# Thirteen searches in split blocks and one in plain blocks, in place of twelve and two

**Profiler page.** How to read it: one execution, slowest core, us unless ns; L and a number is a source line. 1 busy time by engine, 2 the same in 40 slices (tenths; PEclk the granted TensorE clock), 3 DMA queues, 4 the chain that set the end, 5 groups by cost and what they waited for, 6 DMA issues and landing times.

```text
span 2338.7 us, 44880 instructions
## 1 busy us (share of the span) xinstructions
PE 2298.6 (98%) x14762; PEld 2086.4 (89%) x14762; DVE 1685.8 (72%) x2692; ACT 1101.0 (47%) x1708; POOL 616.8 (26%) x416
## 2 busy tenths in 40 slices
PE   8999999999899989999999999999999999999997
PEld 8988899888898889999999999999888888888786
DVE  4444566655644575999999999997677767777557
ACT  4444555543343343445554555454444444444443
POOL 1000100000001000877877778664000000000200
PEclk9999999999999999999999999999999999999999
DMA  9788654566454656888888888887888887887974
GB/s 337 253 280 269 196 154 145 160 229 202 145 181 129 195 144 149 171 195 195 195 199 193 194 196 196 199 196 206 302 288 287 287 272 258 283 292 260 283 227 158
DMA packets 333564, 508.75 MB, mean 218 GB/s; under 512 B 69136, under 2 KB 216848, under 8 KB 325808
## 3 DMA queue, kind: packets, MB, share of 16 engines
q1 hardware_dynamic: 285856, 443.79, 62.7%
q0 software_dynamic: 46928, 63.22, 11.7%
q10 hardware_dynamic: 704, 0.75, 0.1%
HBM read 485.33 MB, written 21.23 MB: 217 GB/s over the span
## 4 chain that ended last, share of the span: by engine, by line
PE 96%; DVE 2%; DMA 2%; ACT 0%; issue 0%; DVEq 0%; POOL 0%; SPq 0%; ACTq 0%
PE ps L817 28%; PE ps L766 28%; PE ps L486 18%; PE ps L492 16%; PE ps L756 2%; DMA region<-in_peer_v_dram 1%; PE ps L676 1%; PE ps L701 1%; PE ps L467 1%; DMA region<-in_x_dram 0%; PE ps L513 0%; DMA weight_ring<-in_w_in_dram 0%; PE ps L738 0%; DVE split_ring L1391 0%; PE ps L599 0%
## 5 line engine op out<-in xcount | busy, mean ns | idle before, releaser
L1391 DVE TENSOR_TENSOR split_ring<-weight_ring,split_ring 128x1024 fp32r<-128x1024 f32 x288 | 351.4, 1228 | 318.3 <-ACT split_ring L904 310.1
L1320 POOL DMA_INDIRECT gates_scratch<-sb_gains x256 | 506.6, 1979 | 266.7 <-PE ps L738 111.1
L817 PE MATMUL ps<-parts,temp_parts 128*128 128x512 f32 x2232 | 526.8, 389 | 1.8 <-ACT parts L1172 1.8
L817 PEld LDWEIGHTS ps<-parts,temp_parts 128*128 128x128 f32 x2232 | 418.7, 188 | 89.8 <-ACT parts L1172 2.6
L766 PE MATMUL ps<-parts,u_hi 128*128 128x240 f32 x3904 | 477.1, 275 | 0.0
L904 ACT ACTIVATE split_ring<-weight_ring 128x1024 fp32r<-128x1024 f32 x288 | 302.6, 1058 | 340.9 <-PE ps L486 213.3
L766 PEld LDWEIGHTS ps<-parts,u_hi 128*128 128x128 f32 x3904 | 456.0, 188 | 0.0
L486 PE MATMUL ps<-split_ring,parts 128*128 128x512 f32 x1872 | 430.1, 390 | 0.6 <-DVE split_ring L1391 0.6
L486 PEld LDWEIGHTS ps<-split_ring,parts 128*128 128x128 f32 x1872 | 350.0, 188 | 73.7 <-DVE split_ring L1391 1.1
L1121 ACT ACTIVATE u_hi<-u_turned 128x1024 fp32r<-128x1024 f32 x244 | 259.0, 1062 | 316.7 <-DVE u_turned L1650 313.4
L1794 DVE TENSOR_TENSOR parts<-region,parts 128x512 fp32r<-128x512 f32 x372 | 245.4, 687 | 201.1 <-ACT parts L1172 201.1
(11 more groups left out here) (231 smaller groups left out, 1458.5 us busy)
## 6 DMA issues: line engine op xcount, KB each, us to landing
u_raw<-in_peer_u_dram SPq DMA_DIRECT2D x1024, 128.0 KB
region<-in_peer_v_dram SPq DMA_DIRECT2D x256, 512.0 KB, 4.9
weight_ring<-in_w_in_dram SPq DMA_DIRECT2D x96, 512.0 KB, 5.0
weight_ring<-in_w_mkv_dram SPq DMA_DIRECT2D x64, 512.0 KB, 3.7
gates_scratch<-temps POOLq DMA_DIRECT2D x16, 1024.0 KB, 7.1
weight_ring<-in_w_o_dram SPq DMA_DIRECT2D x32, 512.0 KB, 4.7
weight_ring<-in_w_mq_dram SPq DMA_DIRECT2D x32, 512.0 KB, 4.2
weight_ring<-in_w_mo_dram SPq DMA_DIRECT2D x32, 512.0 KB, 4.4
```

What stands on the lines that cost most here:

```text
L817: return nc.tensor.matmul(ps[:, 4 * t + q, :], e[:, t * P:(t + 1) * P], v[q], start=first and starts, stop=False, skip_group_check=True)
L1320: pool.indirect_dma_start(gates_by_one, bass.IndirectOffsetOnAxis(ap=idx_all[:, j:j + 1], axis=0), gate_all[:, j:j + 1], None, compute_op= ...
L1391: nc.vector.tensor_tensor(w_lo[j % SPLIT], raw[j % RAW], w_hi[j % SPLIT].bitcast(F32), ALU.subtract).then_inc(lo_ready, 1)
```

**Starting point.**

- median of three runs: 2341.33 us (2340.32 to 2341.51)
- the profiled execution: its time, its span: 2340.44 us, 2338.7 us
- busy TensorE, VectorE, ScalarE, GpSimd: 98%, 72%, 47%, 26% of the span
- chain of work that ended last: TensorE 96%; VectorE 2%; DMA 2%
- TensorE, VectorE busy from 969.3 to 1515.0 us (545.7 us): 545.70 us, 540.03 us
- indirect gate write, issue to landing: 2.6 / 4.9 / 13.6 us (least, median, most)
- V load (512 KB), issue to landing: 3.1 / 4.9 / 12.9 us

**Task.**

```python
s1 = jnp.einsum('bshd,nd->bshn', q[..., 0, :], sub_keys[0])
s2 = jnp.einsum('bshd,nd->bshn', q[..., 1, :], sub_keys[1])
v1, i1 = lax.top_k(s1, 16)
v2, i2 = lax.top_k(s2, 16)
...                                   # the 16 best of the 256 sums v1 + v2
g = jax.nn.softmax(top, axis=-1)
h = jnp.einsum('chkd,cd->chk', u, xt)             # u = rows idx of peer_u
a = gt * jax.nn.gelu(h, approximate=False)
return jnp.einsum('chk,chkd->cd', a, vv)          # vv = rows idx of peer_v
```

**Patch.**

`DENSE` is the number of dense searches, and the number of spread searches, plain blocks and units, and all loop bounds follow from it: six plain blocks become three, twelve spread searches thirteen (108 split blocks with a search become 117), and the split blocks without a search go from 14 to 8.

```diff
         SEARCHES = NT * PH
-        EARLY, DENSE = 2, 2
+        EARLY, DENSE = 2, 1
         SPREAD = SEARCHES - EARLY - DENSE
         NATIVE = 6 * DENSE
         PER = 18
```

**Predicted.** TensorE was taken to bound the kernel where the change acts. A hidden stage 3.3 us shorter, against TensorE idle for 14 us awaiting late gate writes, gave +11 us at the start of mixing: 2353 us, range 2346.5 to 2359.

**After the run.** Slower: a run takes 0.51% more time than it did.

The changed kernel takes 2352.69 us (median of five runs, 2350.05 to 2354.34) against 2340.32 us for the kernel before on the same chip (five runs, 2337.41 to 2341.51). The ratio is 1.0051, with a 95% interval of 1.0041 to 1.0062: slower by 12.4 us. The profiled execution took 2354.34 us, its span 2352.6 us.

What follows compares the result with a forecast made beforehand.

Steps and rivals of the forecast that it cites:

- both ends: Start of mixing: 2353 us if it waits for the last gate writes, 2338 us if they land before TensorE is done.
- 3.3 us off the hidden stage: Hidden stage: three plain blocks of 6.5 us become split blocks of 5.4 us, so it gets about 3.3 us shorter.
- half a microsecond: First split block: VectorE has little slack there, and half a microsecond was allowed for it.
- moved the gate writes by 29 us: Last search: one search turned from dense to spread ends it 29 us later, moving GpSimd's writes to about 1584 to 1624.
- the landing of the last write: End of the last search: the last gate write lands near 1629, at the median of 4.9 us.
- 5 to 7 us to land: Before mixing: gates or V, queued behind the gate writes, take some 5 to 7 us to land.
- one more for the parts: Before mixing: scaling and splitting the loaded gates and V takes one more microsecond.
- forecast 1636: Start of mixing: the first mixing matmul starts near 1636, with TensorE idle for 14 us after hidden units end at 1622.
- the sum of +11 us: Start of mixing: it comes 11 us later in sum, and nothing behind it can take that back.
- strongest way to the other side: Last search: GpSimd writes quicker, landing before TensorE is done; only 3.3 us remain, 2338 us; chance of faster 0.05.

Runs made afterwards that it cites:

- four writes out: The changed kernel without the last four of the sixteen gate writes of the last search, the wait set to the 252 left: 2344.73 us, ratio 1.0014.

**Why the prediction was right.**

The main cause: the change ends the last of the sixteen searches about 30 us later, so its sixteen additive gate writes land at 1625.6 us, after TensorE has finished the hidden units at 1622.8, and mixing, which needs gates and V queued behind those writes, starts 13.2 us after TensorE fell idle. With the last search's writes left out the changed kernel took 2337.75 us against 2340.65 for the kernel before; with them it took 2352.69 against 2340.32. The prediction had named both ends: 2353 us if mixing waits for the writes, 2338 us if it does not. The same writes left out of the kernel before changed nothing that can be measured (2339.87 us).

The mechanism is the one that was forecast. That the time came within 1 us of the forecast is in part luck: several of its terms were off, and the errors cancelled.

Point by point:

- The prediction took 3.3 us off the hidden stage for three plain blocks turned split (6.5 us against 5.4). Measured 2.8 us. The first two split units took 5.86 us (950.09 to 955.95), 0.3 us more than the first two of the kernel before (969.02 to 974.57); in 0.2 us of it TensorE's weight load waited for VectorE's low part. The prediction had allowed half a microsecond for this.
- It moved the gate writes by 29 us. The first one moved by 29.8, the last by 28.2.
- It set the landing of the last write near 1629, at 4.9 us behind its start; it was 1625.6, because the last three writes were issued 1.85 us apart instead of 2.7, and because the last one let the gate request go 3.05 us after its start. The 4.9 us were misread, here and in the table of the profile before: they are the median of 128 gate loads and 16 transfers that first fill the gate table. For the indirect writes themselves the profile has no landing times; where the last one released the gate request, that came 3.0 us after its start, and 3.9 us in the kernel with four writes out, whose last write was 0.85 us longer in issue (2.39 against 1.54 us).
- It gave gates and V 5 to 7 us to land and one more for the parts: 7 us from there to mixing. Measured 10.3 us (1625.65 to 1635.96), 6.9 of them the V load that stood behind the gates and beside three others. These two errors of 3 us cancelled, which is luck: mixing started at 1635.96, forecast 1636.
- It left out what follows the gap. Behind it TensorE ran at a granted clock of 0.50, half of the 1.00 ahead of it, which made the first mixing block 7.25 us instead of 5.48: 1.8 us. Another 1.2 us were lost later in mixing, mainly in a wait for a V load. Against the sum of +11 us stand +10.4 at the start of mixing and these two terms; the median came out at +12.4, inside the range. The Trainium skill's page "TensorE: Matmul & The Clock Gate" (Part 1: The HAM clock gate) says that an idle array falls back to 1.2 GHz and is released by activity; the trace agrees (a granted clock of 1.00 before the gap, 0.50 after it, 1.00 again from 1643.2 on).
- Its strongest way to the other side was a quicker pace of the writes. The pace did rise, but only for the last three, when VectorE had no U units left; before that it was mostly 2.7 us a write, as in the kernel before. The Trainium skill's "GPSIMD Engine Reference" (1. Specifications) states that GpSimd shares its SBUF interfaces with VectorE and that they contend when a VectorE instruction has two SBUF inputs. The trace agrees: a write that met one of VectorE's two-input subtractions at its start took up to 2.60 us, one that met a transpose 1.54 to 1.57 (the last section has the rows). No run here took these subtractions away alone.

What the prediction did not see is that V is not the only thing behind the writes: with the V loads moved ahead, the kernel gained 3 us and not the 5 to 8 then expected, because mixing then waited until 1632.0 for four memsets of padding that stand behind the writes in GpSimd's own queue.

**What to carry to other kernels.**

When work is moved from a dense phase into a spread one, reckon not only what the bounding engine saves but where the last of the moved work ends, and what hangs on that end: here a saving of 2.8 us came with a delay of 28 us to a chain that had about 14 us of room (an estimate: before, the last write began at 1594.40, would let the gate request go some 3.9 us later, as a write of the same 2.4 us did with four writes out, and the request came at 1612.19). Room of this kind does not show as a wait in the profile before; it has to be worked out from the last item's landing to the first thing that needs it. Requests in one queue behind a wait, such as V loads that need no gates, inherit that wait.

**What the runs showed of the hardware that was not expected.**

After an idle gap of 4.5 us (four writes out) TensorE came back at the lower clock, as after the gap of 13.2 us (mean granted clock 0.57 from 1628.6 to 1632.0 us). The first four mixing matmuls took 2.05 us there, 2.04 us after the longer gap, and 1.09 us without a gap. So a gap cost 1.4 to 2.0 us beyond its own length in the three kernels that had one at the start of mixing. Later in mixing, gaps of the same length went either way (timeline of TensorE, changed kernel, then four writes out):

```profile
2219.85 4.59 PE L817 MATMUL ps<-parts,temp_parts 128*128 128x512 f32 x12 [2.04 <-ACT parts L1172]
```

```profile
2215.53 3.02 PE L817 MATMUL ps<-parts,temp_parts 128*128 128x512 f32 x12 [2.05 <-ACT parts L1172]
```

The twelve matmuls behind the first gap took 4.59 us, at a mean granted clock of 0.62 (2219.8 to 2224.3 us); those behind the second took 3.02 us, at 1.00 (2216.0 to 2222.0 us).

How long GpSimd needs to issue an indirect write hung on what VectorE did as the write began (timeline, changed kernel, GpSimd and VectorE alone):

```profile
1559.66 1.23 DVE L1650 STREAM_TRANSPOSE u_turned<-u_raw 128x1024 f32<-128x1024 f32 x1
1560.67 1.54 POOL L1320 DMA_INDIRECT gates_scratch<-sb_gains  x1 [0.30 <-issue]
1560.81 1.18 DVE L1656 TENSOR_TENSOR u_lo<-u_turned,u_hi 128x1024 fp32r<-128x1024 f32 x1
...
1597.09 1.18 DVE L1656 TENSOR_TENSOR u_lo<-u_turned,u_hi 128x1024 fp32r<-128x1024 f32 x1
1597.31 2.39 POOL L1320 DMA_INDIRECT gates_scratch<-sb_gains  x1 [0.30 <-issue]
```

Of the 256 writes of the changed kernel, 168 had a two-input subtraction (L1656) running 0.11 us after their start. All but two of these ended 1.42 to 1.44 us after that subtraction did, so they took up to 2.60 us. In 75 writes VectorE was transposing at that point, and each took 1.54 to 1.57 us, also where a subtraction began a little later, as at 1560.81. (In the other 13 VectorE did something else or nothing.)
